# Four buffers instead of two for the values that GpSimd spreads over segments, in retention, mLSTM and GLA

### What does this kernel compute?

```python
# layer 0: x -> proj = x @ w_in0; retention and mLSTM, 4 heads each, 128 x 128 states
S = exp(c * log_gamma) * S + einsum('bhsd,bhse->bhde', k_dec, v)            # retention
C = decay * C + einsum('bhs,bhsd,bhse->bhde', w_last, k, v)                 # mLSTM
# then w_out0, layer norm, SwiGLU, layer norm
# layer 1: gated DeltaNet and GLA (4 heads, 64 x 128 states)
S = exp(bl)[..., None] * S + einsum('bhsd,bhse->bhde', k * exp(bl - bc), v) # GLA
# then w_out1, layer norm, a mixture of 8 experts (top 2), layer norm
```

### What was edited?

All four spreads of retention and of mLSTM get a buffer of their own in `dring`, and those of GLA too, two in `dring` and two in `proj`, over the keys, queries and values of GLA. GpSimd issues four spreads in a row and no longer waits for state products among them. Behind the reuse of the places stand three waits: mLSTM's part of GpSimd's queue waits for the fourth state product of retention; `lvp` is made ahead of the store of DeltaNet's fourth state and waits for DeltaNet's fourth state product; GLA's first spread waits for `l_wq` 4. DeltaNet's spreads stay as they are.

```diff
-        vb = [carve(dring, 4480, 1152, SEGS, 128), carve(dring, 0, 1152, SEGS, 128)]
+        vb = [carve(dring, at_, 1152, SEGS, 128) for at_ in (4480, 0, 1152, 2304)]
...
-        lb = [carve(dring, 1280, 1152, SEGS, 128), carve(dring, 2432, 1152, SEGS, 128)]
+        lb = [carve(dring, 1280, 1152, SEGS, 128), carve(dring, 2432, 1152, SEGS, 128), carve(proj, 20 * T, 1152, SEGS, 128), carve(proj, 16 * T, 1152, SEGS, 128)]
...
             for h in range(H):
-                if h >= 2:
-                    pool.wait_ge(*at("r_state_pe", h - 1))
-                G.tensor_tensor(vb[h % 2][0:R2], ...
+                G.tensor_tensor(vb[h][0:R2], ...
...
             pool.wait_ge(*at("m_tok", 6))
+            pool.wait_ge(*at("r_state_pe", 4))
...
             for h in range(H):
-                if h >= 2:
-                    pool.wait_ge(*at("m_state_pe", h - 1))
-                G.tensor_tensor(vb[h % 2][0:R2], ...
+                G.tensor_tensor(vb[h][0:R2], ...
...
             for h in range(H):
+                if h == H - 1:
+                    pool.wait_ge(*at("l_tok", 3))
+                    pool.wait_ge(*at("g_state_pe", 4))
+                    G.tensor_tensor(lvp[0:R2], ...).then_inc(s("l_vb0"), 1)
                 pool.wait_ge(*at("g_stu", h + 1))
...
-            pool.wait_ge(*at("l_tok", 3))
-            last = G.tensor_tensor(lvp[0:R2], ...
-            last.then_inc(s("l_vb0"), 1)
+            pool.wait_ge(*at("l_wq", 4))
             for h in range(H):
-                if h >= 2:
-                    pool.wait_ge(*at("l_state_pe", h - 1))
-                G.tensor_tensor(lb[h % 2][0:R2], ...
+                G.tensor_tensor(lb[h][0:R2], ...
```

More of the change, by code:

```diff
@@ L827, in r_state @@
                 pe.wait_ge(*at("r_vb", h + 1))
-                state_mm("r_", h, ktok, vd, vb[h % 2], slice(128 * h, 128 * h + 128), RPAIRS[h], 0)
+                state_mm("r_", h, ktok, vd, vb[h], slice(128 * h, 128 * h + 128), RPAIRS[h], 0)
             def decays(h, bank, free):
@@ L855, in m_state @@
                 pe.wait_ge(*at("m_vb", h + 1))
-                state_mm("m_", h, ktok, vd, vb[h % 2], slice(128 * h, 128 * h + 128), MPAIRS[h], 5)
+                state_mm("m_", h, ktok, vd, vb[h], slice(128 * h, 128 * h + 128), MPAIRS[h], 5)
             pe.wait_ge(*at("xlo", 2))
@@ L1240, in _ @@
                     last = mm(PS[:, b, :], ktl[0:R2, 2, 128 * (h // 2):128 * (h // 2) + 128],
-                              lb[h % 2][0:R2, 1 + 4 * j:5 + 4 * j, :].rearrange("p a b -> p (a b)"), start=True, stop=True)
+                              lb[h][0:R2, 1 + 4 * j:5 + 4 * j, :].rearrange("p a b -> p (a b)"), start=True, stop=True)
                 last.then_inc(s("l_state_pe"), 1)
@@ L1831, in _ @@
             for h in range(H):
-                if h >= 2:
-                    pool.wait_ge(*at("r_state_pe", h - 1))
-                G.tensor_tensor(vb[h % 2][0:R2], vtok[0:R2, 2, 128 * h:128 * h + 128].unsqueeze(1).to_broadcast([R2, SEGS, 128]),
+                G.tensor_tensor(vb[h][0:R2], vtok[0:R2, 2, 128 * h:128 * h + 128].unsqueeze(1).to_broadcast([R2, SEGS, 128]),
                                 gk2[0:R2, h, :].unsqueeze(2).to_broadcast([R2, SEGS, 128]), MUL).then_inc(s("r_vb"), 1)
@@ L1891, in _ @@
             for h in range(H):
+                if h == H - 1:
+                    pool.wait_ge(*at("l_tok", 3))
+                    pool.wait_ge(*at("g_state_pe", 4))
+                    G.tensor_tensor(lvp[0:R2], vtl[0:R2, 2, :].rearrange("p (a b) -> p a b", a=4),
+                                    blk[0:R2, 0:1].unsqueeze(2).to_broadcast([R2, 4, 128]), MUL).then_inc(s("l_vb0"), 1)
                 pool.wait_ge(*at("g_stu", h + 1))
@@ L1895, in _ @@
             pool.dma_start(O["prompt_gdn"][0].rearrange("h d e -> d h e"), sg[:, 2]).then_inc(s("st_gp"), 16)
-            pool.wait_ge(*at("l_tok", 3))
-            last = G.tensor_tensor(lvp[0:R2], vtl[0:R2, 2, :].rearrange("p (a b) -> p a b", a=4),
-                                   blk[0:R2, 0:1].unsqueeze(2).to_broadcast([R2, 4, 128]), MUL)
-            last.then_inc(s("l_vb0"), 1)
+            pool.wait_ge(*at("l_wq", 4))
             for h in range(H):
-                if h >= 2:
-                    pool.wait_ge(*at("l_state_pe", h - 1))
-                G.tensor_tensor(lb[h % 2][0:R2], vtl[0:R2, 2, 128 * h:128 * h + 128].unsqueeze(1).to_broadcast([R2, SEGS, 128]),
+                G.tensor_tensor(lb[h][0:R2], vtl[0:R2, 2, 128 * h:128 * h + 128].unsqueeze(1).to_broadcast([R2, SEGS, 128]),
                                 blk[0:R2].unsqueeze(2).to_broadcast([R2, SEGS, 128]), MUL).then_inc(s("l_vb"), 1)
```

### What does the profiler show before the change?

The page is one execution under the profiler, slowest core; times in us unless marked ns, Lnnn a source line. Parts: engine busy times, 40 slices in busy tenths (PEclk is TensorE's granted clock), DMA queues, the critical chain, the costliest instruction groups (busy, mean ns, idle before and its releaser), DMA issues.

```text
span 1501.1 us, 18616 instructions
## 1 busy us (share of the span) xinstructions
PE 1416.5 (94%) x8014; PEld 1212.6 (81%) x8014; DVE 995.6 (66%) x948; ACT 724.3 (48%) x608; POOL 259.8 (17%) x166
## 2 busy tenths in 40 slices
PE   7999997999999989999999897999999999999994
PEld 6898886899999778997568476788888878888882
DVE  4533476544454668753865755878888779798886
ACT  3434422432332566311321444676777667777771
POOL 0110302000000001001520030001000004367661
PEclk9999998999999989999898997999999999999997
DMA  7432734636424023211336176899999984400003
GB/s 257 151 99 85 237 99 135 215 118 193 154 85 148 22 83 97 89 43 57 91 114 224 38 289 224 331 394 372 377 370 395 378 326 174 168 15 15 15 15 100
DMA packets 80891, 254.81 MB, mean 170 GB/s; under 512 B 11569, under 2 KB 47701, under 8 KB 68009
## 3 DMA queue, kind: packets, MB, share of 16 engines
q1 hardware_dynamic: 66008, 224.53, 41.5%
q0 software_dynamic: 14800, 29.10, 6.3%
HBM read 306.09 MB, written 16.70 MB: 215 GB/s over the span
## 4 chain that ended last, share of the span: by engine, by line
PE 77%; DVE 10%; DMA 6%; ACT 4%; issue 3%; POOL 0%; POOLq 0%; SPq 0%; DVEq 0%; ACTq 0%
PE PS L619 11%; PE PS L621 10%; PE PS L620 10%; PE PS L1323 7%; PE PS L1325 7%; PE PS L1328 7%; DMA u_raw<-in_w_moe 4%; PE PS L599 3%; PE PS L1346 3%; PE PS L1347 3%; PE PS L1350 3%; PE PS L1025 2%; ACT u_hi L1743 1%; PE PS L737 1%; PE PS L743 1%
## 5 line engine op out<-in xcount | busy, mean ns | idle before, releaser
L2607 DVE TENSOR_TENSOR u_lo<-u_raw,u_hi 128x2816 fp32r<-128x2816 f32 x144 | 442.7, 3091 | 116.6 <-ACT u_hi L1743 115.5
L1743 ACT ACTIVATE u_hi<-u_raw 128x2816 fp32r<-128x2816 f32 x144 | 368.2, 2562 | 167.8 <-DMA u_raw<-in_w_moe 114.6
L619 PE MATMUL PS<-x_in_hi,p_hi 128*128 128x304 f32 x480 | 157.3, 328 | 10.5 <-DVE x_in_lo L1987 10.5
L620 PE MATMUL PS<-x_in_lo,p_hi 128*128 128x304 f32 x480 | 147.5, 307 | 0.0
L621 PE MATMUL PS<-x_in_hi,p_lo 128*128 128x304 f32 x480 | 147.5, 307 | 0.0
L1323 PE MATMUL PS<-u_hi,xg_hi 128*128 128x512 f32 x576 | 142.3, 379 | 4.9 <-DVE xg_lo L2689 2.5
L1325 PE MATMUL PS<-u_hi,xg_lo 128*128 128x512 f32 x576 | 142.5, 380 | 0.0
L1933 POOL DMA_INDIRECT u_raw<-in_w_moe,wpick x48 | 125.7, 2618 | 89.6 <-PE PS L1328 63.7
L1328 PE MATMUL PS<-u_lo,xg_hi 128*128 128x512 f32 x576 | 140.6, 376 | 0.0
L619 PE MATMUL PS<-x_out_hi,w_parts 128*128 128x304 f32 x416 | 128.3, 308 | 4.9 <-DVE x_out_lo L1987 4.8
L621 PE MATMUL PS<-x_out_hi,w_parts 128*128 128x304 f32 x416 | 127.3, 306 | 0.0
(11 more groups left out here) (532 smaller groups left out, 2509.4 us busy)
## 6 DMA issues: line engine op xcount, KB each, us to landing
u_raw<-in_w_moe SPq DMA_DIRECT2D x96, 1408.0 KB, 8.5
p_raw<-in_w_first SPq DMA_DIRECT2D x40, 512.0 KB, 3.5
p_raw<-in_w_second SPq DMA_DIRECT2D x28, 512.0 KB, 3.5
dring<-in_ffn_w_down SPq DMA_DIRECT2D x8, 1408.0 KB, 6.9
wring<-in_ffn_w_gate SPq DMA_DIRECT2D x9, 1024.0 KB, 5.5
wring<-in_ffn_w_up SPq DMA_DIRECT2D x9, 1024.0 KB, 8.6
wring<-in_w_out SPq DMA_DIRECT2D x2, 2048.0 KB, 7.7
o_rows<-zT POOLq DMA_DIRECT2D x6, 512.0 KB, 6.5
```

Of the source, the lines that this page charges most:

```text
L619: mm(out, w[0], x[0], start=start, stop=False)
L620: mm(out, w[0], x[1], start=False, stop=False)
L1743: A(uhi[n % HIS][:], uraw[n % RAW][:], COPY).then_inc(s("u_hi"), 1)
L2607: TT(ulo[n % RAW][:], uraw[n % RAW][:], uhi[n % HIS][:].bitcast(F32), SUB).then_inc(s("u_lo"), 1)
```

### How fast was the old version?

| | |
|---|---|
| median of three runs | 1493.66 us (1491.66 to 1498.23) |
| span of the profiled execution | 1501.1 us |
| TensorE busy | 1416.5 us, 94% of the span |
| VectorE busy | 995.6 us, 66% |
| ScalarE busy | 724.3 us, 48% |
| GpSimd busy | 259.8 us, 17% |
| retention and mLSTM spreads | 76 to 228 us of the span |
| GLA spreads | 749 to 787 us |
| experts | from about 865 us on |

### Faster or slower?

Run time stayed within half a per cent, down by 0.38%.

The changed kernel takes 1488.78 us (median of 20 runs) where the kernel before takes 1495.65 us (20 runs); the ratio is 0.9962 with a 95% interval of 0.9947 to 0.9976. By that ratio it is 5.7 us less, where the sum of the prediction said 5.6; the two medians are 6.9 us apart. It was measured twice more, beside the experiments: 0.9957 (0.9935 to 0.9978) and 0.9926 (0.9899 to 0.9953).

A forecast was written before the change was run, and what follows sets the result against it. The prediction took VectorE, held by GpSimd's spreads on the chain to TensorE's waits, as the cost. 3.5 + 1.6 + 0.5 = 5.6 us off 1493.7 gave 1488.1 us, own range 1486.5 to 1489.8, chance 0.53.

The forecast's parts named there:

- the sum of the prediction: Whole kernel: mLSTM 3.5, GLA 1.6 and chunk states 0.5 make 5.6 us less, 1488.1 us.
- mLSTM, 3.5 us: Four VectorE multiplications, held beside GpSimd's spreads, fall from 4.83 to 1.3 us; all 3.5 us reach TensorE.
- GLA, 1.6 us: Multiplication L2097 falls from 3.07 to 1.43 us without a spread beside it; all 1.6 us fits in TensorE's 2.9 us wait.
- Chunk states, 0.5 us out of 0 to 0.6: In GLA, VectorE's `wtm` is freed of GpSimd; of TensorE's 0.6 us wait for chunk states, 0.5 is saved.
- The bound of 1.8 us on the other side: GLA's chunk states, now starting beside the last spread, might be held for up to 1.8 us; booked as 0.
- Retention, zero: Multiplication L2182 gets back 1.9 us, but TensorE waits for nothing there, so zero is booked.
- The price of the new places: VectorE's L2002 may be held beside moved spreads, 4.3 us at worst in retention, 1.2 in mLSTM; hidden, so 0.
- The rival that it gives more back: Clock around mLSTM's shorter wait stays up or returns sooner: up to 2.4 us more, 8.0 in all; chance 0.17.
- The weight stream moves along: The experts' part follows TensorE and its weight stream starts behind GLA's store, so it moves along whole.

The follow-up runs named there:

- e3: Changed kernel with extra reading spreads nobody needs, four behind mLSTM's first state product and three behind GLA's second; ratio to before 1.0033.
- e4: Changed kernel with memsets, which only write, at the places where extra spreads were tried in mLSTM and GLA, with the same waits; ratio to before 0.9975.
- e1: Only mLSTM gets four buffers and loses its waits; retention and GLA stay as in the kernel before; ratio to before 0.9979.
- e2: Only GLA's part of the change; the edits of retention and mLSTM undone in the changed kernel; ratio to before 0.9979.
- e5: The changed kernel again without any edit, a second execution under the profile; ratio to before 0.9957, span 1489.9 us.
- e6: Changed kernel with four reading spreads nobody needs added in retention, behind its first state product; ratio to before 0.9969.
- e11: The changed kernel a third time without any edit, beside a kernel with added matmuls; ratio to before 0.9926.
- e12: Kernel before the change, with matmuls nobody reads added in TensorE's waits, two in mLSTM and three in GLA; ratio to before 1.0008.

### Why was the prediction right, and which of its steps were not, point by point?

*Where the gain comes from.* The waits taken off GpSimd's queue are not what pays; taking its spreads out of VectorE's way is: e3 puts spreads back and loses more than the gain, e4 has the same waits without the reading and loses nothing in GLA, and e1 and e2 free one mixer each.

*mLSTM, 3.5 us.* Measured 3.6 (9.05 to 5.46), in each profile that has the change. The wait behind it was forecast at 2.7 us and came out at 2.6 in e5, e6 and e11, and at 1.8 in the first profile, where the state products came late at half clock.

*GLA, 1.6 us.* Measured 1.64. That TensorE's wait would be down by 1.3 to 1.6 us did not show between the two profiles, where it went from 2.9 to 3.2: the prediction knew of the low clock in this stretch, but not that it had shortened the wait of before, by slowing the work ahead of it. Against e1, with full clock, the wait is down by 1.3.

*Chunk states, 0.5 us out of 0 to 0.6.* The wait fell from 0.6 to 0.2, so 0.4. The bound of 1.8 us on the other side did not come true: four of the L2579 from 754.81 on ran beside the last spread, which ended at 756.15, and the slowest of all sixteen took 0.36 us:

```profile
L2579 DVE SCALAR_TENSOR_TENSOR dring<-dring,proj,PS x16: 338/346/355, 754.8 to 761.1; 64x128 f32<-64x128 f32 x16
```

The row of the nearest operation, L2111 with one input from SBUF, had told it rightly.

*Retention, zero.* Measured as zero, with four spreads beside the multiplication instead of the two of the kernel before (e6).

*The price of the new places.* I had bounded the hold of one L2002 by 4.3 us, since a `wtm` instruction had been held across `lvp` and two spreads. That did not happen. In the changed kernel VectorE got in after each spread: the three took 2.02, 1.73 and 2.21 us, and the one in mLSTM 2.15 (forecast: up to 1.2 us held; it was 0.9):

```profile
77.23 2.02 DVE L1999 TENSOR_TENSOR p_lo<-p_raw,p_hi 128x1024 fp32r<-128x1024 f32 x1 [3.22 <-ACT p_hi L1418]
80.58 1.73 DVE L1999 TENSOR_TENSOR p_lo<-p_raw,p_hi 128x1024 fp32r<-128x1024 f32 x1 [1.32 <-ACT p_hi L1418]
85.22 2.21 DVE L1999 TENSOR_TENSOR p_lo<-p_raw,p_hi 128x1024 fp32r<-128x1024 f32 x1 [2.92 <-ACT p_hi L1418]
...
186.85 2.15 DVE L1999 TENSOR_TENSOR p_lo<-p_raw,p_hi 128x1024 fp32r<-128x1024 f32 x1 [9.12 <-ACT p_hi L1418]
```

Why the `wtm` instruction of the kernel before waited for three of GpSimd's instructions in a row stays open.

*The sum*, 5.6 us, is 5.7 in the first set of timed runs. The third set (0.9926) would be 11 us, and its interval leaves out the sum's 0.9962 by a little. The steps measured one by one make 3.6 + 1.64 + 0.4 = 5.6 us, so what that set has beyond them has no place in the chain that I can name. It goes in part with the clock: the runs of the changed kernel had a mean granted clock of 0.968 in that set and those of before 0.964 (0.967 and 0.966 in the second set), and within either kernel 0.01 more of it goes with about 11 us less. A straight-line fit of the times of each set, against kernel and clock, leaves 3.9 us (within 1.1) to the change in the second set and 4.8 (within 2.6) in the third; these are estimates, and whether the change itself raises the mean clock is not shown. So the timed runs bear the sum out in size, not to the tenth.

*The clock.* The rival that it gives more back showed at most in part: around mLSTM's shorter wait the clock still fell (e5: 0.83 and 0.50 in the stretches 228 to 232 and 232 to 236). Matmuls behind the wait ran at 1.2 GHz for 5 us before, for 4.9 to 5.3 in e5, e6 and e11, and for 3.4 in the first profile and e1. At half speed the 1.5 us less give back under 0.8. What I had not listed is that it may take back some ahead of the wait, 1.5 us near 148 (0.3 us ahead at 144 us, 1.2 late at 151) and 2.1 us at L729 in the first profile. It hides the whole gain of mLSTM in a comparison of two single profiles, where the matmul starts at 231.55 and 231.69.

*The weight stream moves along.* At the experts' first matmul the profile after is 4.6 us ahead (869.53 before, 864.90 after). The remaining 10.7 us of the difference in span arise behind it, where the kernels are the same. They are the profile's of before: from this matmul to the end it has 631.5 us, the one after 620.9, and the other twelve profiles 619.8 to 625.9, among them that of e12, the kernel before with added matmuls, with 623.2. The 4.6 us are not the change's alone either. In GLA, from L729 to the output matmul, 3.1 us are gone, of which 1.6 are the hold and 1.5 the low clock of before.

### What carries over to other kernels?

A wait in a queue that nobody waits for is free, but the moment it ends is not: it decides when that engine's work runs, and whose way it is in. Where an instruction is several times longer than its twin of the same shape, look at what GpSimd does at that time before you look for a dependency. And compare the stretch between two instructions of the chain, not the time of day in two profiles: here the stretch told 3.6 us five times alike, where the clock had moved the time of day by as much.

### What was not expected of the hardware?

VectorE's multiplication by a column (128x304 in 0.37 us) is held by GpSimd's memset (3.62 us for four, three of them held; alone 1.24), whereas one with two SBUF inputs is not (1.42 us beside memsets, 2.89 beside reading spreads). A memset of 48x1152 on GpSimd takes 1.1 us, the spread of the same size 2.1. And one matmul of 128x512 on these inputs is two records 0.43 us apart, 0.89 us in all, at a granted clock of 1.00.
